# Feed-forward tail: VectorE turns the gated middle of the last chunk, where TensorE turned it before

## The chip, the cores and the metric

The kernel runs on one core of one Trainium2 chip. The metric is the device time of one execution in microseconds (us). Engines are named TensorE (PE in the rows; PEld is its weight load), VectorE (DVE), ScalarE (ACT), GpSimd (POOL) and SyncE (SP, which here only issues DMAs).

## The reference, cut to what matters

The program is a stack of two transformer blocks for 256 tokens of width 1024. Four times in it, under the names `ffa0`, `ffb0`, `ffa1` and `ffb1`, the same feed-forward is computed:

```python
def swiglu(x, w_gate_up, w_down):
    g, u = jnp.split(x @ w_gate_up, 2, axis=-1)
    return (jax.nn.silu(g) * u) @ w_down

h = h + FFN_RES_SCALE * swiglu(rms_norm(h, ffa_norm[i]), ffa_w_gate_up[i], ffa_w_down[i])
```

`w_gate_up` is 1024 x 5632 and `w_down` is 2816 x 1024. What the product `silu(g) * u` gives (the gated middle, 256 tokens x 2816) has to be turned, columns onto partitions, before it can be multiplied by `w_down`. The change concerns that turning alone; the arithmetic stays the same.

## The kernel before

All weights come through one stream of units of 1 MB (128 x 2048 floats) in the order of use. SyncE loads unit u into `raw`, a ring of three slots, as soon as VectorE has finished with unit u-3 there. Each unit is split into two parts so that three products give float32 precision: ScalarE writes the high part `w_hi` (`split_hi`, L272), and VectorE writes the low part `w_lo` as the difference (`split_lo`, L277). ScalarE and VectorE run `LEAD` = 2 units ahead of TensorE. Every product is then three matmuls (L310, L311, L312): high by high, high by low, low by high.

A feed-forward walks over 11 chunks (`NFC`) of 256 middle columns. For chunk c TensorE makes gate and up side by side (two units, `tensor_up_half`), ScalarE takes silu of the gate (L668), VectorE multiplies by up (`both`, L705) and leaves the gated middle in `mid`, two tiles t of 128 tokens. Two chunks later TensorE multiplies the turned middle by the chunk's unit of `w_down` (`tensor_down_half`, once for each half of the 1024 output columns, 12 matmuls each). Before that, ScalarE copies the turned middle into its high part `a_hi` (`hi`, L676) and VectorE takes the low part `a_lo` (`lo`, L712).

There are two ways to turn the middle. For chunks 0 to 9 VectorE does it: `vector_back` (L628) issues 16 stream transposes of 32 x 128 elements, four for each quarter of the token rows, from `mid` into `turned`, a double buffer in `arena`. For chunk 10, the last, TensorE does it: `tensor_back` issues four 128 x 128 transposes (L315) into PSUM bank `BACK`, behind the products of chunk 8 with `w_down` and ahead of those of chunk 9.

What follows the last up-projection is called the tail here. The units are counted from the feed-forward's first: 28 and 29 are gate and up of chunk 10, and 30, 31 and 32 are `w_down` of chunks 8, 9 and 10; 33 to 36 belong to the next stage. TensorE's order in the tail is: chunk 8 (24 matmuls), the four transposes, first half of chunk 9 (12 matmuls), first half of chunk 10 (12), second half of chunk 9 (12), transposes for the next stage's input (`hand`), second half of chunk 10. Before chunk 10's first half it calls `take_down`, which waits for `w_hi` and `w_lo` of unit 32 and for `a_hi` and `a_lo` of chunk 10. The order on every engine is written out by hand in the four functions below, and each engine runs its queue in that order; semaphores that count finished instructions tie the engines together.

Of the kernel before, what the change touches and what calls it, by code (L numbers as in the profile page):

```python
# [16 lines left out]
P = 128  # L17
T, D = 256, 1024
NT, KC = T // P, D // P
BLK, UB = 512, 4  # L20
FF, FC = 2816, 256
NFC = FF // FC
# [120 lines left out]
def build(nc, a, stop=None):  # L143
    with ExitStack() as ctx:
# [3 lines left out]
        def sem(name):  # L148
            return ctx.enter_context(nc.semaphore(name))


        pe_done, act_done = Signal(sem("pe_done")), Signal(sem("act_done"))
        dve_done, pool_done = Signal(sem("dve_done")), Signal(sem("pool_done"))
# [21 lines left out]
        mid = sb("mid", [NT, BLK])  # L175
# [7 lines left out]
        arena = sb("arena", [17408])  # L183
        banks = ctx.enter_context(nc.psum_tensor("banks", [P, 8, BLK], F32))
        bank = [banks[:, b, :] for b in range(8)]
        ACC, BACK = (0, 1, 2, 3), 6

        def gu(c):

# [40 lines left out]
        first, at = {}, 0  # L230
# [83 lines left out]
        def transpose_to(pe, out, src):  # L314
            return pe.transpose(out, src, ident[0:src.shape[0], 0:src.shape[0]])  # L315
# [242 lines left out]
        def ffn_up(n, c):  # L558
            return first[n] + (2 * c if c < 2 else 3 * c - 2)
# [36 lines left out]

        turned = view(12896, 2, 2, T)

        def turned_by_tensor(c):

            return c == NFC - 1

        def back_at(c):
            if turned_by_tensor(c):
                return bank[BACK][:, :].rearrange("p (f t) -> p f t", f=2)
            return turned[:, c % 2, :, :]

        def tensor_back(pe, key, c):
            pe.wait_ge(*dve_done["mid", key, c, 0])
            pe.wait_ge(*dve_done["mid", key, c, 1])  # L610
            b = c % 2
            for f in range(2):
                for t in range(NT):
                    at = f * T + t * P
                    last = transpose_to(pe, bank[BACK][:, at:at + P], mid[:, t, b * FC + f * P:b * FC + (f + 1) * P])
            last.then_inc(*pe_done.mark("back", key, c))

        def vector_back(dve, key, c, quarters):

            b = c % 2  # L620
            for q in quarters:
                if q == 0:
                    dve.wait_ge(*dve_done["mid", key, c, 1])
                rows = slice(q * BLOCK, (q + 1) * BLOCK)
                src = mid[rows, :, b * FC:(b + 1) * FC].rearrange("p t (f o j) -> p t f o j", f=2, j=BLOCK)
                for o in range(P // BLOCK):
                    dst = turned[o * BLOCK:(o + 1) * BLOCK, b, :, :].rearrange("p f (t o i) -> p t f o i", t=NT, i=BLOCK)
                    last = dve.transpose(dst[:, :, :, q, :], src[:, :, :, o, :])  # L628
            last.then_inc(*dve_done.mark("back", key, c))

        def tensor_ffn(pe, n, prev, hand):
            def ready(k):
                (wait_first(pe, k) if n == "ffa0" else wait_lift(pe, n, k))

            tensor_up_half(pe, n, 0, 0, first[n], lambda: tensor_normed(pe, n, prev, 1), ready)
            if n in CROSSED:
                tensor_up_half(pe, n, 1, 0, first[n] + 1)
                tensor_up_half(pe, n, 0, 1, first[n] + 2, None, ready)
                tensor_up_half(pe, n, 1, 1, first[n] + 3)
            else:  # L640
                tensor_up_half(pe, n, 0, 1, first[n] + 1, None, ready)
                tensor_up_half(pe, n, 1, 0, first[n] + 2)
                tensor_up_half(pe, n, 1, 1, first[n] + 3)
            for c in range(2, NFC):
                def free(t, c=c):
                    pe.wait_ge(*dve_done["mid", n, 0 if c == 2 else c - 1, t])
                tensor_up_half(pe, n, c, 0, ffn_up(n, c), free=free)
                tensor_up_half(pe, n, c, 1, ffn_up(n, c) + 1)
                take_down(pe, n, c - 2)
                for half in range(2):  # L650
                    tensor_down_half(pe, n, c - 2, half)
                pe_done.also("used", ffn_down(n, c - 2))
            tensor_back(pe, n, NFC - 1)
            for half in range(2):
                for c in (NFC - 2, NFC - 1):
                    if half == 0:
                        take_down(pe, n, c)
                    tensor_down_half(pe, n, c, half)
                    if half == 1:
                        pe_done.also("used", ffn_down(n, c))  # L660
                    if half == 1 and c == NFC - 2:
                        hand()

        def scalar_ffn(act, n, prev, hand):
            def silu(c):
                for t in range(NT):
                    act.wait_ge(*pe_done["up", n, c, t])
                    act.activation(gated[:, 2 * (c % 2) + t, :], bank[gu(c)[t]][:, 0:FC], ACT.Silu,  # L668
                                   scale=rstd(t)).then_inc(*act_done.mark("silu", n, c, t))

            def hi(c):
                b = c % 2
                act.wait_ge(*(pe_done if turned_by_tensor(c) else dve_done)["back", n, c])
                if c >= 2:
                    act.wait_ge(*pe_done["down", n, c - 2, 1])
                act.activation(a_hi[:, 2 * b:2 * b + 2, :], back_at(c),  # L676
                               ACT.Copy).then_inc(*act_done.mark("a_hi", n, c))

            if n != "ffa0":
                split_hi(act, ffn_up(n, 0) + LEAD)  # L680
                scalar_normed(act, n, 1, n, prev)
            else:
                scalar_first_rest(act)
            split_hi(act, first[n] + 1 + LEAD)
            if n not in CROSSED:
                silu(0)
            for c in range(1, NFC):
                split_hi(act, ffn_up(n, c) + LEAD)
                if n in CROSSED and c == 1:
                    silu(0)  # L690
                split_hi(act, ffn_up(n, c) + 1 + LEAD)
                hi(c - 1)
                silu(c)
                if c >= 2:
                    split_hi(act, ffn_down(n, c - 2) + LEAD)
            hi(NFC - 1)
            split_hi(act, ffn_down(n, NFC - 2) + LEAD)
            hand()
            split_hi(act, ffn_down(n, NFC - 1) + LEAD)

        def vector_ffn(dve, n, prev, hand):
            def both(c):
                for t in range(NT):
                    dve.wait_ge(*act_done["silu", n, c, t])
                    dve.scalar_tensor_tensor(mid[:, t, c % 2 * FC:(c % 2 + 1) * FC], bank[gu(c)[t]][:, FC:2 * FC], rstd(t),  # L705
                                             gated[:, 2 * (c % 2) + t, :], ALU.mult,
                                             ALU.mult).then_inc(*dve_done.mark("mid", n, c, t))

            def lo(c):
                b = c % 2  # L710
                dve.wait_ge(*act_done["a_hi", n, c])
                dve.tensor_tensor(a_lo[:, 2 * b:2 * b + 2, :], back_at(c), f32(a_hi[:, 2 * b:2 * b + 2, :]),  # L712
                                  ALU.subtract).then_inc(*dve_done.mark("a_lo", n, c))

            if n != "ffa0":
                split_lo(dve, ffn_up(n, 0) + LEAD)
                vector_normed(dve, n, 1, n)
            else:
                vector_first_rest(dve)
            split_lo(dve, first[n] + 1 + LEAD)  # L720
            if n not in CROSSED:
                both(0)
            for c in range(1, NFC):
                if n not in CROSSED or c > 1:
                    vector_back(dve, n, c - 1, (0, 1))
                split_lo(dve, ffn_up(n, c) + LEAD)
                if n in CROSSED and c == 1:
                    both(0)
                    vector_back(dve, n, 0, (0, 1))
                vector_back(dve, n, c - 1, (2, 3))  # L730
                split_lo(dve, ffn_up(n, c) + 1 + LEAD)
                lo(c - 1)
                both(c)
                if c >= 2:
                    split_lo(dve, ffn_down(n, c - 2) + LEAD)
            lo(NFC - 1)
            split_lo(dve, ffn_down(n, NFC - 2) + LEAD)
            vector_acc_to_h(dve, n, n, NFC - 1, 0.5, 0)
            hand()
            vector_acc_to_h(dve, n, n, NFC - 1, 0.5, 1)  # L740
            split_lo(dve, ffn_down(n, NFC - 1) + LEAD)
# [2126 lines left out]
```

## Time and profile before

| what | value |
|---|---|
| median of 3 runs | 2054.88 us (2054.25 to 2054.99) |
| the profiled execution's own time | 2054.01 us |
| its span, first to last instruction | 2052.2 us |
| TensorE busy | 2034.9 us, 99% of the span |
| VectorE busy | 1541.2 us, 75% |
| ScalarE busy | 1081.9 us, 53% |
| 16-transpose turns on VectorE | 640 instructions, 40 turns |
| transposes of `mid` on TensorE | 16 instructions, 4 turns |

The profiled execution lies 0.87 us below the median; 1.8 us of its time lie outside the span. TensorE is the engine that is nearly always busy, so time is lost or won where TensorE waits or is given less to do. Busy shares are averages over the whole program; the tails come up only four times in it, at about 174 to 192, 454 to 474, 665 to 685 and 976 to 996 us of the span.

### The profile page before, as it was taken

Reading aid. Unit: us, or ns where it says so; the run is one execution under the profiler, and the core shown is the slowest. Engines: PE = TensorE matmul, PEld = TensorE weight load, DVE = VectorE, ACT = ScalarE, POOL = GpSimd, SP = SyncE. Lnnn points to the kernel's source line nnn. Section 1 sums busy time; section 2 is a strip of 40 time slices with the busy share of each in tenths; the row PEclk is TensorE's granted clock in tenths of the full one; section 3 lists DMA queues with packets and bytes.
Section 4 is the critical chain, followed back from the end, with each engine's and each line's share of the span. In section 5 each row is a group of like instructions: output and inputs, shape, how many; then the busy total and the mean of one; then the engine's idle time right before and its main releaser. Section 6 shows DMA issues by size and latency. Waiting matters only on the chain.

```text
span 2052.2 us, 26293 instructions
## 1 busy us (share of the span) xinstructions
PE 2034.9 (99%) x10354; PEld 1710.4 (83%) x10354; DVE 1541.2 (75%) x2455; ACT 1081.9 (53%) x1339; POOL 31.2 (2%) x42
## 2 busy tenths in 40 slices
PE   9999999999999999999999999999999999999998
PEld 7888788888888888888888888888888888888887
DVE  7886668876987567888675755899989857767775
ACT  6445654446444556444557556656566654444443
POOL 0100000000000000000100000000000000000000
PEclk9999999999999999999999999999999999999999
DMA  7654345554555342555554435476699998777773
GB/s 266 220 191 178 124 149 200 190 191 179 199 191 193 145 173 95 200 190 200 190 194 155 172 136 201 145 234 228 226 293 289 294 338 318 297 310 284 275 289 113
DMA packets 96601, 433.75 MB, mean 211 GB/s; under 512 B 7680, under 2 KB 41104, under 8 KB 51936
## 3 DMA queue, kind: packets, MB, share of 16 engines
q1 hardware_dynamic: 95152, 426.50, 58.3%
q0 software_dynamic: 1328, 5.58, 0.8%
q8 instruction: 83, 1.36, 0.3%
q14 instruction: 38, 0.31, 0.0%
HBM read 397.45 MB, written 34.60 MB: 211 GB/s over the span
## 4 chain that ended last, share of the span: by engine, by line
PE 96%; DVE 2%; ACT 1%; issue 1%; DMA 0%; SPq 0%; POOL 0%; POOLq 0%; DVEq 0%; ACTq 0%
PE banks L310 24%; PE banks L312 24%; PE banks L311 24%; PE banks L2377 12%; PE banks L2376 5%; PE banks L315 3%; PE banks L2298 1%; PE banks L971 1%; PE banks L939 1%; PE banks L2379 1%; DVE w_lo L277 1%; PE banks L2134 0%; ACT w_hi L272 0%; DMA h<-in_x 0%; ACT arena L1002 0%
## 5 line engine op out<-in xcount | busy, mean ns | idle before, releaser
L277 DVE TENSOR_TENSOR w_lo<-raw,w_hi 128x2048 fp32r<-128x2048 f32 x336 | 768.8, 2290 | 280.2 <-ACT w_hi L272 279.6
L272 ACT ACTIVATE w_hi<-raw 128x2048 fp32r<-128x2048 f32 x336 | 642.5, 1914 | 490.3 <-PE banks L312 472.8
L310 PE MATMUL banks<-w_hi,x_both 128*128 128x512 f32 (+1 forms) x1584 | 619.5, 391 | 2.5 <-ACT w_hi L272 0.7
L312 PE MATMUL banks<-w_hi,x_both 128*128 128x512 f32 (+1 forms) x1584 | 615.2, 388 | 0.0
L311 PE MATMUL banks<-w_lo,x_both 128*128 128x512 f32 (+1 forms) x1584 | 614.8, 388 | 0.0
L310 PEld LDWEIGHTS banks<-w_hi,x_both 128*128 128x128 f32 x1584 | 297.5, 188 | 65.1 <-issue 1.6
L312 PEld LDWEIGHTS banks<-w_hi,x_both 128*128 128x128 f32 x1584 | 297.4, 188 | 61.7
L311 PEld LDWEIGHTS banks<-w_lo,x_both 128*128 128x128 f32 x1584 | 297.6, 188 | 59.4
L310 PE MATMUL banks<-w_hi,a_both 128*128 128x512 f32 x608 | 239.5, 394 | 0.2 <-DVE a_both L1059 0.2
L312 PE MATMUL banks<-w_hi,a_both 128*128 128x512 f32 x608 | 236.9, 390 | 0.0
L311 PE MATMUL banks<-w_lo,a_both 128*128 128x512 f32 x608 | 236.7, 389 | 0.0
L628 DVE STREAM_TRANSPOSE arena<-mid 32x128 f32<-32x128 f32 x640 | 193.5, 302 | 9.1
L2377 PE MATMUL banks<-x_both,w_hi 128*128 128x512 f32 x512 | 193.6, 401 | 0.0
L2377 PE MATMUL banks<-a_both,w_hi 128*128 128x512 f32 x512 | 184.6, 395 | 0.0
L2376 PE MATMUL banks<-a_both,w_lo 128*128 128x256 f32 x512 | 142.6, 279 | 0.0
L312 PEld LDWEIGHTS banks<-w_hi,a_both 128*128 128x128 f32 x608 | 114.1, 188 | 24.0
L310 PEld LDWEIGHTS banks<-w_hi,a_both 128*128 128x128 f32 x608 | 114.2, 188 | 22.9 <-DVE a_both L1059 0.4
L311 PEld LDWEIGHTS banks<-w_lo,a_both 128*128 128x128 f32 x608 | 114.2, 188 | 22.7
L2377 PEld LDWEIGHTS banks<-a_both,w_hi 128*128 128x128 f32 x512 | 96.1, 188 | 22.9
L2376 PE MATMUL banks<-x_both,w_lo 128*128 128x256 f32 x384 | 107.3, 279 | 0.0
L2377 PEld LDWEIGHTS banks<-x_both,w_hi 128*128 128x128 f32 x512 | 96.2, 188 | 11.5
L2376 PEld LDWEIGHTS banks<-a_both,w_lo 128*128 128x128 f32 x512 | 96.5, 188 | 0.0
(221 smaller groups left out, 1715.5 us busy)
## 6 DMA issues: line engine op xcount, KB each, us to landing
raw<-in_w SPq DMA_DIRECT2D x338, 1024.0 KB, 4.8
parked_t<-arena SPq DMA_DIRECT2D x32, 512.0 KB, 9.5
arena<-parked_t SPq DMA_DIRECT2D x8, 2048.0 KB, 9.9
arena<-parked_a SPq DMA_DIRECT2D x32, 512.0 KB, 5.8
parked_a<-one_i SPq DMA_DIRECT2D x21, 512.0 KB, 8.2
parked_a<-mid SPq DMA_DIRECT2D x11, 512.0 KB, 7.7
raw<-in_w SPq DMA_DIRECT2D x8, 256.0 KB, 6.0
one_i<-in_alibi POOLq DMA_DIRECT2D x1, 1024.0 KB, 5.2
```

What stands on the lines that cost most here:

```text
L272: act.activation(w_hi[:, u % RING, :, :], raw[:, u % RING, :, :], ACT.Copy).then_inc(*act_done.mark("w_hi", u))
L277: e.tensor_tensor(w_lo[:, u % RING, :, :], raw[:, u % RING, :, :], f32(w_hi[:, u % RING, :, :]), ALU.subtract).then_inc(*dve_done.mark("w_ ...
L310: pe.matmul(out, hi, w_hi[:, s, b, 0:width], start=start, stop=False)
L311: pe.matmul(out, hi, w_lo[:, s, b, 0:width], start=False, stop=False)
L312: return pe.matmul(out, lo, w_hi[:, s, b, 0:width], start=False, stop=stop)
L315: return pe.transpose(out, src, ident[0:src.shape[0], 0:src.shape[0]])
L628: last = dve.transpose(dst[:, :, :, q, :], src[:, :, :, o, :])
L939: last = pe.matmul(bank[b][:, j * nk:(j + 1) * nk], self.q(h0 + j, n), self.k(h0 + j)[:, k0:k0 + nk], start=True, stop=not self.masks)
L971: last = pe.matmul(bank[b][:, (j if self.wide else 0) * P:(j + 1 if self.wide else 1) * P], self.v(rh + j, tile), ext[:, r % 2, (j * len(t ...
L2298: last = pe.matmul(bank[banks[j // 4]][:, j % 4 * P:(j % 4 + 1) * P], hot_i[:, slot, j // 2, :, j % 2], hot_j[:, slot, 1 + k, j // 2, :, j ...
L2376: pe.matmul(out[:, 0:T], w_lo[:, s, k // 2, at:at + P], hi, start=False, stop=False)
L2377: last = pe.matmul(out[:, :], w_hi[:, s, k // 2, at:at + P], both, start=k == 0, stop=k == KC - 1)
```

## The change

`tensor_back`, the four transposes of chunk 10 on TensorE, is taken out with its PSUM bank. `back_at` now always names `turned`, so that ScalarE's `hi` and VectorE's `lo` read chunk 10 from SBUF like every other chunk. VectorE calls `vector_back` for chunk 10 with all four quarters, right behind `both(10)` and ahead of `split_lo` of unit 32.

```diff
-        def turned_by_tensor(c):
-            return c == NFC - 1
         def back_at(c):
-            if turned_by_tensor(c):
-                return bank[BACK][:, :].rearrange("p (f t) -> p f t", f=2)
             return turned[:, c % 2, :, :]
-        def tensor_back(pe, key, c):
-            pe.wait_ge(*dve_done["mid", key, c, 0])
-            pe.wait_ge(*dve_done["mid", key, c, 1])
-            b = c % 2
-            for f in range(2):
-                for t in range(NT):
-                    at = f * T + t * P
-                    last = transpose_to(pe, bank[BACK][:, at:at + P], mid[:, t, b * FC + f * P:b * FC + (f + 1) * P])
-            last.then_inc(*pe_done.mark("back", key, c))
...
                 pe_done.also("used", ffn_down(n, c - 2))
-            tensor_back(pe, n, NFC - 1)
             for half in range(2):
...
-                act.wait_ge(*(pe_done if turned_by_tensor(c) else dve_done)["back", n, c])
+                act.wait_ge(*dve_done["back", n, c])
...
                 lo(c - 1)
                 both(c)
+                if c == NFC - 1:
+                    vector_back(dve, n, c, range(4))
                 if c >= 2:
                     split_lo(dve, ffn_down(n, c - 2) + LEAD)
             lo(NFC - 1)
```

VectorE's order in the tail of `ffa0` before, from the low part of unit 31 on (`mid` is the gated middle, `w_lo` a low part of weights, `a_both` the turned middle's parts, `h` the sum that the next stage reads):

```order
L277 TENSOR_TENSOR w_lo<-raw,w_hi 128x2048 [waits act_done]
L712 TENSOR_TENSOR a_both<-arena,a_both 128x2x256 [waits act_done]
L705 SCALAR_TENSOR_TENSOR mid<-banks,small,gated 128x256 [waits act_done] x2
L277 TENSOR_TENSOR w_lo<-raw,w_hi 128x2048 [waits act_done]
L712 TENSOR_TENSOR a_both<-banks,a_both 128x2x256 [waits act_done]
L277 TENSOR_TENSOR w_lo<-raw,w_hi 128x2048 [waits act_done]
L747 SCALAR_TENSOR_TENSOR h<-banks,h 128x512 [waits pe_done]
```

The second L277 here is unit 32 and the second L712 is `a_lo` of chunk 10. The same place in the changed kernel, whose line numbers are smaller by 15 to 17 in this part:

```order
L277 TENSOR_TENSOR w_lo<-raw,w_hi 128x2048 [waits act_done]
L695 TENSOR_TENSOR a_both<-arena,a_both 128x2x256 [waits act_done]
L688 SCALAR_TENSOR_TENSOR mid<-banks,small,gated 128x256 [waits act_done] x2
L612 STREAM_TRANSPOSE arena<-mid 32x2x2x32 [waits dve_done]
L612 STREAM_TRANSPOSE arena<-mid 32x2x2x32 x15
L277 TENSOR_TENSOR w_lo<-raw,w_hi 128x2048 [waits act_done]
L695 TENSOR_TENSOR a_both<-arena,a_both 128x2x256 [waits act_done]
L277 TENSOR_TENSOR w_lo<-raw,w_hi 128x2048 [waits act_done]
L732 SCALAR_TENSOR_TENSOR h<-banks,h 128x512 [waits pe_done]
```

The 16 stream transposes now stand between the gated middle and unit 32's low part, and so ahead of `a_lo` of chunk 10 as well. On TensorE the difference in the same tail is this, between the last matmuls of chunk 8 and the first of chunk 9:

```order
 L311 MATMUL banks<-w_lo,a_both 128x512
 L312 MATMUL banks<-w_hi,a_both 128x512
-L315 MATMUL banks<-consts_sb,mid 128x128 [waits dve_done]
-L315 MATMUL banks<-consts_sb,mid 128x128 x3
 L310 MATMUL banks<-w_hi,a_both 128x512 [waits act_done,dve_done]
 L311 MATMUL banks<-w_lo,a_both 128x512
```

The four transposes are gone and nothing else moved on TensorE; ScalarE and SyncE keep their orders.

## Rows read from the trace of the kernel before

**Rows 1.** The page: busy time, share of the span and instructions of each engine.

```profile
PE 2034.9 (99%) x10354; PEld 1710.4 (83%) x10354; DVE 1541.2 (75%) x2455; ACT 1081.9 (53%) x1339; POOL 31.2 (2%) x42
```

**Rows 2.** Waits of PE, longest first: us in total, times, longest.

```profile
PE banks L315 <- DMA consts_sb<-in_consts: 2.7, 1, 2.7
PE banks L939 <- ACT arena L1002: 1.3, 1, 1.3
```

**Rows 3.** Timeline of DVE, first tail: start, us, line, shapes, [idle before <-releaser].

```profile
174.85 0.48 DVE L705 SCALAR_TENSOR_TENSOR mid<-banks,small,gated 128x256 f32<-128x256 f32 x1 [0.65 <-ACT gated L668]
176.65 2.29 DVE L277 TENSOR_TENSOR w_lo<-raw,w_hi 128x2048 fp32r<-128x2048 f32 x1 [1.32 <-ACT w_hi L272]
180.85 0.69 DVE L712 TENSOR_TENSOR a_both<-banks,a_both 128x512 fp32r<-128x512 f32 x1 [1.91 <-ACT a_both L676]
...
185.72 1.29 DVE L747 SCALAR_TENSOR_TENSOR h<-banks,h 128x512 f32<-128x512 f32 x2 [0.77 <-PE banks L312]
```

**Rows 4.** Timeline of PE, first tail, around the four transposes.

```profile
178.90 0.39 PE L310 MATMUL banks<-w_hi,a_both 128*128 128x512 f32 x1
...
179.35 0.39 PE L312 MATMUL banks<-w_hi,a_both 128*128 128x512 f32 x1
179.59 0.60 PE L315 MATMUL banks<-consts_sb,mid 128*128 128x128 f32 x4
179.94 0.48 PE L310 MATMUL banks<-w_hi,a_both 128*128 128x512 f32 x1
180.25 0.40 PE L311 MATMUL banks<-w_lo,a_both 128*128 128x512 f32 x1
...
182.79 0.39 PE L310 MATMUL banks<-w_hi,a_both 128*128 128x512 f32 x1
183.02 0.39 PE L311 MATMUL banks<-w_lo,a_both 128*128 128x512 f32 x1
```

**Rows 5.** Timeline of ACT, first tail.

```profile
174.71 1.91 ACT L272 ACTIVATE w_hi<-raw 128x2048 fp32r<-128x2048 f32 x1
180.22 0.60 ACT L676 ACTIVATE a_both<-banks 128x512 fp32r<-128x512 f32 x1 [3.60 <-PE banks L315]
...
190.32 3.73 ACT L272 ACTIVATE w_hi<-raw 128x2048 fp32r<-128x2048 f32 x2
```

**Rows 6.** Timeline of DVE in ffa1, chunk 0, turned in one piece.

```profile
519.08 0.48 DVE L705 SCALAR_TENSOR_TENSOR mid<-banks,small,gated 128x256 f32<-128x256 f32 x1 [1.25 <-ACT gated L668]
519.60 5.07 DVE L628 STREAM_TRANSPOSE arena<-mid 32x128 f32<-32x128 f32 x16
524.70 2.29 DVE L277 TENSOR_TENSOR w_lo<-raw,w_hi 128x2048 fp32r<-128x2048 f32 x1
526.91 0.68 DVE L712 TENSOR_TENSOR a_both<-arena,a_both 128x512 fp32r<-128x512 f32 x1
```

**Rows 7.** Timeline of all engines at the start, a wait of PE on DVE.

```profile
8.78 0.69 DVE L298 TENSOR_TENSOR w_lo<-raw,w_hi 128x512 fp32r<-128x512 f32 x1 [0.78 <-ACT w_hi L292]
...
9.58 0.19 PEld L310 LDWEIGHTS banks<-w_hi,x_both 128*128 128x128 f32 x1 [0.38 <-issue]
9.61 0.47 PE L310 MATMUL banks<-w_hi,x_both 128*128 128x512 f32 x1
...
9.92 0.40 PE L311 MATMUL banks<-w_lo,x_both 128*128 128x512 f32 x1
```

**Rows 8.** Waits of DVE: the row of a_lo of the last chunk.

```profile
DVE a_both L712 <- ACT a_both L676: 7.6, 4, 1.9
```

**Rows 9.** A load's issue in the first tail (timeline of SP), and all loads' landing (DMA view).

```profile
178.97 0.33 SPq L264 DMA_DIRECT2D raw<-in_w  x1
...
raw<-in_w SPq DMA_DIRECT2D x338, 1024.0 KB, 4.8
```

**Rows 10.** Busy by window behind PE's 1.3 us wait: PE, PEld, DVE, ACT, POOL, PEclk, DMA.

```profile
235.66:238.00 2.34, 2.14 (x17) 1.88 (x18) 2.20 (x13) 1.85 (x9) 0.00 (x0) 1.00 1.02 431
```

More of the change, by code:

```diff
@@ L185, in build @@
         bank = [banks[:, b, :] for b in range(8)]
-        ACC, BACK = (0, 1, 2, 3), 6
+        ACC = (0, 1, 2, 3)
         def gu(c):
```

## The prediction

> **What bounds the kernel now.** I read the page first. TensorE is busy for 99% of the span and VectorE for 75% [rows 1], so a change counts by what it does to the moments at which TensorE can start. Then the waits of TensorE: the longest is 2.7 us, for the first constants, and the longest in the body is 1.3 us, once [rows 2]. There is hardly any slack in which a delay could vanish, and no wait of a tail is in that list: before the change TensorE does not stop in a tail at all. So I went to the timelines of VectorE, TensorE and ScalarE in the first tail, to see by how much each operand is early. The one that matters is the operand of chunk 10, because its turning is what the change moves.
>
> In the tail of `ffa0`, VectorE finishes the gated middle of chunk 10 at 174.85 + 0.48 = 175.33, idles 1.32 us for ScalarE, writes `w_lo` of unit 32 from 176.65 to 178.94, idles 1.91 us for `a_hi`, and writes `a_lo` from 180.85 to 181.54 [rows 3]. TensorE needs that `a_lo` for the first matmul of chunk 10's first half, which starts at 182.79 [rows 4]. `a_lo` is 1.25 us early, and that is all the slack there is. The other three tails are alike: the wait of 1.91 us ahead of `a_lo` comes four times, 7.6 us in all, longest 1.9 [rows 8].
>
> **The change part by part.**
>
> *What TensorE loses.* The last matmul of chunk 8 starts at 179.35, the four transposes at 179.59, the first two matmuls of chunk 9 at 179.94 and 180.25 [rows 4]. Without transposes the matmuls follow one another as they do just ahead: two steps from 178.90 to 179.35, 0.225 us each [rows 4]; over the longer stream I take 0.227. Chunk 9 would then begin at 179.58 and its second matmul at 179.81, against 180.25: the transposes cost 0.44 us of TensorE's time. After 12 matmuls of 0.227 us TensorE would stand before chunk 10 at 179.58 + 2.72 = 182.30, where it stood at 182.79 before (0.05 us of that difference is the slightly slower pace behind the transposes).
>
> *What VectorE gains.* 16 stream transposes stand behind the gated middle, then the low part of unit 32, then `a_lo`. Exactly this sequence is in the trace: in `ffa1`, whose chunk 0 is turned in one piece, the second half of the gated middle starts at 519.08, the 16 transposes at 519.60 (5.07 us), `w_lo` at 524.70 and `a_lo` at 526.91, ending at 527.59 [rows 6]. From the start of the gated middle's second half to the end of `a_lo` that is 8.51 us. In the tail the sequence starts at 174.85, so `a_lo` ends at 174.85 + 8.51 = 183.36, 1.82 us later than before, and later than TensorE comes.
>
> Two other operands could stretch it. `w_hi` of unit 32 is done at 174.71 + 1.91 = 176.62 [rows 5], long before VectorE comes to its low part at 180.47. `a_hi` waits for the last stream transpose, at 180.44, and takes 0.60 us [rows 5], so it is there at about 181.1, ahead of `a_lo`'s start at 182.68. Neither adds anything. The idle 1.32 and 1.91 us of VectorE hide 3.2 us of the 5.1 us of transposes; the rest, and not the whole, is the delay of 1.82.
>
> The row shows `a_lo` starting 0.08 us before the end of `w_lo` (526.91 against 524.70 + 2.29) [rows 6]. The Trainium skill, "VectorE: DVE Perf Modes", section "The DRAIN you can't avoid", says that the next operation does not start until the pipe is empty. By that rule each tail would be 0.08 us longer and the result about 0.3 us higher; the measurement decides, and the sum goes by the row.
>
> *How TensorE resumes.* After a wait on VectorE at the start of the program, `w_lo` ends at 9.47, the weight load starts at 9.58, the matmul at 9.61 and the next matmul at 9.92, 0.31 us behind instead of 0.227 [rows 7]. So the guarded matmul starts 0.14 us behind `a_lo`, at 183.50, and the second at 183.81. TensorE waits 183.50 - 182.30 = 1.20 us. The trace has no wait at this place; bounds for the release are nothing (183.36) and the whole 0.38 us of idle that the row at the start has (183.74). I take 0.14, from the nearest row.
>
> *Per tail.* Second matmul of chunk 10 at 183.81 instead of 183.02 [rows 4]: +0.79 us. With the bounds of the release it is +0.65 to +1.03. What TensorE saves by the transposes is contained in it: 1.20 us of wait plus 0.08 of slower resumption, less 0.49.
>
> *What is late behind it.* VectorE's next work is the low part of unit 33, which then ends about 185.6; the sum into `h` that follows waits for TensorE (it had been idle for 0.77 us at 185.72 [rows 3]) and moves with TensorE to 186.5, so nothing new is late. `hi` sits in front of `split_hi` of unit 33 on ScalarE, which slips from 180.72 to about 181.0 and still ends before VectorE wants it. On SyncE's queue the load of unit 35 waits for unit 32's low part: it was issued at 178.97, right behind 178.94 [rows 9], and now goes out at about 182.8. With the median landing of 4.8 us [rows 9] it is there at 187.6. ScalarE takes it up second in the pair of splits that starts at 190.32, so not before 192.1 [rows 5]. 4.5 us cover it; cost nothing.
>
> *The sum.* Four tails at +0.79 are +3.1 us: 2054.01 becomes 2057.1 for the profiled execution, which is 0.87 below the median; the median goes from 2054.88 to **2058.0**. That is +0.15%, inside the 0.2% (4.1 us) that a measurement of this kernel can tell from no change. By the bounds of the release alone it is 2057.5 to 2059.0.
>
> **The rivals.**
>
> *Cover holds.* VectorE has 25% of the span free, TensorE 1% [rows 1]; moving work from the one to the other pays, and the transposes disappear in VectorE's 3.2 idle us. Then TensorE gains 0.49 us per tail, 2.0 in all: 2052.9. The Trainium skill, "Perfetto Trace Analysis", section "Identifying the Most-Contended Engine", says to optimize the engine with the highest occupancy first, and would come out here. Against it: the new `a_lo` would have to end by 182.16, while rows 3 and 6 put it at 183.36; the transposes would need 1.2 us less than the 5.07 of their twin. Chance 0.05.
>
> *The clock falls.* A wait of 1.20 us in each tail could let TensorE's clock drop from 2.4 to 1.2 GHz. The 12 matmuls behind it would take 0.227 us more each: 4 x 2.7 = 10.9 us on top, 2068.9, clearly slower. It decides as soon as two matmuls per tail run at the lower level (0.45 us, where 0.24 suffice to pass 2059.0). The Trainium skill, "TensorE: Matmul & The Clock Gate", section "Why this matters for your kernels", warns of idle gaps between bursts of matmuls for this reason. Against it: behind the 1.3 us wait in the body the granted clock is 1.00, which is 2.4 GHz [rows 2, 10], and that wait is longer than the new one. Chance 0.05.
>
> *The late load.* If unit 35 landed more than 9.3 us after its issue, ScalarE and with it TensorE would wait for it; at 10.5 us this adds 1.2 us per tail, 4.8 in all, 2062.8. Against it stands the median of 4.8. Chance 0.04.
>
> *Partly absorbed.* TensorE's next wait behind a tail could shrink by what the tail lost. The waits in the list are released by ScalarE and VectorE, which follow TensorE and shift with it [rows 2]; at half the loss the time is 2056.4. Chance 0.06.
>
> **How the numbers follow.** The forecast has 0.80. The median of runs may itself be off by the 0.7 us between the runs shown, and the release by its bounds; so about a tenth of the forecast's chance lies above 2059.0. Slower by over 0.2%: 0.05 + 0.04 + 0.09 = 0.18. Faster by over 0.2% would need 2050.8, which even the full cover does not reach: 0.02. Within 0.2%: 0.80. The range is 2055.8 to 2060.4: the forecast, its bounds and the drift of the runs, the partly absorbed case, and some of a late load; the cover and the clock are left out (0.10).
>
> **What would show it.** In the changed profile TensorE's waits must list the first matmul of a product from `w_hi` and `a_both` (L310), released by VectorE's `a_both` (L695), four times at 1.2 us each. The DVE timeline must show 16 stream transposes of 5.07 us 0.04 us behind the last gated middle, and `a_lo` ending 8.51 us after that middle's start. The granted clock must read 1.00 behind the waits, and ScalarE's second split of the next pair must not wait for a DMA. Waits under 0.5 us would prove the cover right and me wrong; a wait near 1.2 us with a total over 2059 would say that something behind it, the clock or a load, costs more than the wait.

## The result, and the profile after

The changed kernel takes 2058.43 us (median of 20 runs, 2056.98 to 2059.73), the kernel before, measured beside it, 2055.01 us (20 runs, 2053.65 to 2055.87): +3.4 us, ratio 1.0017 with a 95% interval of 1.0010 to 1.0023. Forecast were +3.1 us and 2058.0 us.

The waits of PE in the changed kernel, longest in total first (us in total, times, longest), begin with a row that [rows 2] did not have:

```profile
PE banks L310 <- DVE a_both L695: 4.1, 4, 1.0
PE banks L315 <- DMA consts_sb<-in_consts: 2.7, 1, 2.7
PE banks L315 <- DMA h<-in_x: 1.5, 1, 1.5
PE banks L924 <- ACT arena L987: 1.3, 1, 1.3
```

TensorE now waits four times, about 1.0 us each, at a first matmul of a product with `w_hi` and `a_both`, for VectorE's `a_lo`. Where that is in the first tail, the timeline of DVE shows, in place of [rows 3]:

```profile
176.62 0.48 DVE L688 SCALAR_TENSOR_TENSOR mid<-banks,small,gated 128x256 f32<-128x256 f32 x1 [0.65 <-ACT gated L651]
177.14 5.05 DVE L612 STREAM_TRANSPOSE arena<-mid 32x128 f32<-32x128 f32 x16
182.22 2.29 DVE L277 TENSOR_TENSOR w_lo<-raw,w_hi 128x2048 fp32r<-128x2048 f32 x1
184.43 0.68 DVE L695 TENSOR_TENSOR a_both<-arena,a_both 128x512 fp32r<-128x512 f32 x1
...
188.30 1.29 DVE L732 SCALAR_TENSOR_TENSOR h<-banks,h 128x512 f32<-128x512 f32 x2 [0.98 <-PE banks L312]
```

and the timeline of PE around the wait, in place of [rows 4]; the second fence has the row of the same matmul from each of the other three tails:

```profile
183.62 0.39 PE L311 MATMUL banks<-w_lo,a_both 128*128 128x512 f32 x1
183.85 0.39 PE L312 MATMUL banks<-w_hi,a_both 128*128 128x512 f32 x1
185.26 0.47 PE L310 MATMUL banks<-w_hi,a_both 128*128 128x512 f32 x1 [1.03 <-DVE a_both L695]
185.56 0.39 PE L311 MATMUL banks<-w_lo,a_both 128*128 128x512 f32 x1
```

```profile
466.37 0.47 PE L310 MATMUL banks<-w_hi,a_both 128*128 128x512 f32 x1 [1.02 <-DVE a_both L695]
677.97 0.47 PE L310 MATMUL banks<-w_hi,a_both 128*128 128x512 f32 x1 [1.02 <-DVE a_both L695]
990.07 0.47 PE L310 MATMUL banks<-w_hi,a_both 128*128 128x512 f32 x1 [1.02 <-DVE a_both L695]
```

The reader is to see three things. VectorE goes through the turn, the low part and `a_lo` without a gap: its two idle stretches of [rows 3] are gone, and it still ends late, at 184.43 + 0.68 = 185.11. TensorE would have gone on at 183.85 + 0.227 = 184.08 and goes on at 185.26, so the wait from start to start is 1.18 us (the 1.03 of the row is shorter because a matmul counts as busy for 0.39 us while the next may start after 0.227). And the next matmul follows at 185.56, 0.30 us later, as in [rows 7].

**One marker for all kernels.** The first tail starts 1.77 us later in this execution than in that of before (176.62 against 174.85), so clock times of two traces cannot be compared. The cause lies in the program's start, which the change does not touch; the timeline of PE there (the kernel before had 0.66 and 1.26 us in these two places, and a wait of 1.01 for `h`):

```profile
7.83 1.11 PE L315 MATMUL banks<-consts_sb,h 128*128 128x128 f32 x4 [1.49 <-DMA h<-in_x]
8.73 2.34 PE L315 MATMUL banks<-consts_sb 128*128 128x128 f32 x10
```

In the traces of the experiments below the first tail starts 0.95 to 1.88 us later than in that of before, also where the change is not in the kernel; what sets it is not shown. The later tails start 2.57, 3.37 and 4.22 us later than in the trace of before (457.74 against 455.17, 669.33 against 665.96, 981.43 against 977.21): each tail loses about 0.8 us more, and nothing in between gives it back. The late start and the four tails are together the 5.0 us by which the span grew, from 2052.2 to 2057.2, while the medians differ by 3.4. So I measure each tail from the start of the second half of the gated middle to the second matmul of chunk 10. Before, that is 183.02 - 174.85 = 8.17 us [rows 3, 4]; after, 185.56 - 176.62 = 8.94, +0.77 us; the other three tails give +0.79, +0.79 and +0.77.

**What did not happen.** The granted clock in the windows behind the four waits (columns: length, then PE, PEld, DVE, ACT, POOL busy, then the clock, the DMA share, GB/s):

```profile
185.26:188.00 2.74, 2.74 (x12) 2.27 (x13) 2.06 (x1) 0.00 (x0) 0.00 (x0) 1.00 0.81 290
466.37:469.00 2.63, 2.63 (x12) 2.19 (x13) 2.05 (x1) 0.00 (x0) 0.00 (x0) 1.00 0.81 280
677.97:681.00 3.03, 3.03 (x13) 2.51 (x14) 2.05 (x1) 0.00 (x0) 0.00 (x0) 1.00 0.90 311
990.07:993.00 2.93, 2.93 (x13) 2.42 (x14) 2.05 (x1) 0.00 (x0) 0.00 (x0) 1.00 0.89 257
```

It is 1.00, the level of 2.4 GHz, in each, and from the second matmul behind each wait on the matmuls step by 0.23 us. The timeline of ACT in the first tail, in place of [rows 5], and under it SyncE's next two loads:

```profile
182.22 0.63 ACT L659 ACTIVATE a_both<-arena 128x512 fp32r<-128x512 f32 x1 [3.83 <-DVE arena L612]
182.76 1.90 ACT L272 ACTIVATE w_hi<-raw 128x2048 fp32r<-128x2048 f32 x1
...
192.90 3.73 ACT L272 ACTIVATE w_hi<-raw 128x2048 fp32r<-128x2048 f32 x2
```

```profile
184.54 3.13 SPq L264 DMA_DIRECT2D raw<-in_w  x2
```

`a_hi` is done at 182.85, 1.6 us before VectorE uses it. The two splits from 192.90 on follow one another without a wait for a DMA, although the DMA share behind the wait is now 0.81 (in the kernel before 0.11, from 182.79 to 185.50): the load of unit 35 went out late, at 184.54, and was still early enough.

### The profile page after: what moved, and what is told of

The parts are those of the page before. It is cut to its first block, busy times and chain, and to the rows that moved or that the text cites. A ratio compares the mean times of both kernels' runs of the same rounds, so it can differ in the third digit from the quotient of the medians.

```text
span 2057.2 us, 26321 instructions
## 1 busy us (share of the span) xinstructions
PE 2035.3 (99%) x10338; PEld 1710.8 (83%) x10338; DVE 1559.8 (76%) x2519; ACT 1081.6 (53%) x1339; POOL 31.1 (2%) x42
## 4 chain that ended last, share of the span: by engine, by line
PE 94%; DVE 3%; ACT 1%; issue 1%; DMA 0%; SPq 0%; POOL 0%; POOLq 0%; DVEq 0%; ACTq 0%
PE banks L310 23%; PE banks L312 23%; PE banks L311 23%; PE banks L2362 12%; PE banks L2361 5%; PE banks L315 3%; PE banks L2283 1%; PE banks L956 1%; PE banks L924 1%; DVE w_lo L277 1%; DVE arena L612 1%; PE banks L2364 1%; PE banks L2119 0%; ACT w_hi L272 0%; DMA h<-in_x 0%
## 5 line engine op out<-in xcount | busy, mean ns | idle before, releaser
L277 DVE TENSOR_TENSOR w_lo<-raw,w_hi 128x2048 fp32r<-128x2048 f32 x336 | 768.6, 2290 | 270.5 <-ACT w_hi L272 269.8
L612 DVE STREAM_TRANSPOSE arena<-mid 32x128 f32<-32x128 f32 x704 | 212.9, 302 | 10.1
```

The costliest lines, as they stand in the source:

```text
L277: e.tensor_tensor(w_lo[:, u % RING, :, :], raw[:, u % RING, :, :], f32(w_hi[:, u % RING, :, :]), ALU.subtract).then_inc(*dve_done.mark("w_ ...
```

## The experiments

Each experiment is compared with the kernel before, run on the same chip. "Marker" is the stretch defined above, in the first tail; the times from which it is taken stand beside it.

| kernel | first tail, from, to | marker, us | against 8.17 | times 4 | median against before, us | ratio, 95% interval |
|---|---|---|---|---|---|---|
| the change | 176.62 to 185.56 | 8.94 | +0.77 | +3.1 | +3.42 | 1.0017 (1.0010 to 1.0023) |
| both turn | 175.80 to 184.75 | 8.95 | +0.78 | +3.1 | +3.60 | 1.0018 (1.0008 to 1.0027) |
| none turns | 176.73 to 184.41 | 7.68 | -0.49 | -2.0 | -1.30 | 0.9995 (0.9986 to 1.0004) |
| w_lo and a_lo in parts | 175.84 to 183.51 | 7.67 | -0.50 | -2.0 | -1.89 | 0.9990 (0.9981 to 0.9999) |
| w_lo alone in parts | 176.06 to 183.94 | 7.88 | -0.29 | -1.2 | -0.84 | 0.9995 (0.9986 to 1.0004) |
| four more transposes | 176.10 to 186.33 | 10.23 | +2.06 | +8.2 | +11.36 | 1.0054 (1.0039 to 1.0069) |
| turn behind w_lo | 176.39 to 187.54 | 11.15 | +2.98 | +11.9 | +15.85 | 1.0074 (1.0061 to 1.0088) |
| turn done twice | 176.58 to 190.86 | 14.28 | +6.11 | +24.4 | +32.75 | 1.0155 (1.0140 to 1.0171) |

The marker ends at the second matmul behind the wait, so it holds the wait and little of what a slower clock costs after it: 0.26 us in the last two kernels, where the second matmul of the first tail already comes 0.57 and 0.56 us behind the first instead of 0.31.

**Both engines turn.** In the kernel before:

```diff
                 both(c)
+                if c == NFC - 1:
+                    vector_back(dve, n, c, range(4))
                 if c >= 2:
```

> The kernel before, with the 16 stream transposes of the last chunk added on VectorE at the place where the change has them, into a buffer that nobody reads; TensorE keeps its four transposes. Theory (the loss is set by the end of a_lo on VectorE, whatever TensorE does ahead of it): a_lo ends 8.51 us after the start of the last gated middle, as in the changed kernel, so TensorE resumes at the same moment and the four extra transposes cost nothing; +0.8 us per tail, +3.2 us in all, the same as the changed kernel, with a wait of about 0.7 us start to start at the first matmul of the last chunk where the changed kernel has 1.18. Rival (TensorE's work adds up, the price of a turn on TensorE is saved whatever VectorE does): 0.49 us per tail more than the changed kernel, +5.2 us over before.

Measured: +3.60 us, as much as the change. The start of the marker in the timeline of DVE, and the timeline of PE at the wait, first tail:

```profile
175.80 0.48 DVE L705 SCALAR_TENSOR_TENSOR mid<-banks,small,gated 128x256 f32<-128x256 f32 x1 [0.65 <-ACT gated L668]
```

```profile
184.44 0.47 PE L310 MATMUL banks<-w_hi,a_both 128*128 128x512 f32 x1 [0.53 <-DVE a_both L712]
184.75 0.40 PE L311 MATMUL banks<-w_lo,a_both 128*128 128x512 f32 x1
```

The wait is 0.53 instead of 1.03 us, and the matmul behind it comes at the same distance from the gated middle (184.75 - 175.80 = 8.95). TensorE spends the time that it would have waited on its four transposes. Taking them away is worth nothing once VectorE is late; the price of the change is VectorE's chain alone. The rival's +5.2 us is still inside the interval of the medians (+1.6 to +5.5), but the trace leaves no room for it: it needs 1.3 us per tail, and the marker shows 0.78.

**None turns.** Chunk 10's product is left with the turned middle of chunk 8. In the changed kernel:

```diff
-                act.wait_ge(*dve_done["back", n, c])
+                act.wait_ge(*dve_done["back", n, min(c, NFC - 2)])
...
-                if c == NFC - 1:
-                    vector_back(dve, n, c, range(4))
```

> The changed kernel without the turning of the last chunk: neither engine turns it, the last chunk's product uses what chunk 8 left in the buffer. This is the half of the change that takes work off TensorE, alone. Theory: no wait at the last chunk, TensorE runs 0.49 us per tail less, -2.0 us against before (-0.1%). Rival (TensorE was not the bound in the tail, the next stage's operand is): no difference from before. If the delay of the changed kernel came from somewhere else than the 16 stream transposes, the loss of 3.4 us would still be there.

Measured: -1.30 us; by the interval alone no difference cannot be excluded. The trace decides; the marker's start on DVE, and PE around the first matmul of chunk 10 (184.19):

```profile
176.73 0.48 DVE L688 SCALAR_TENSOR_TENSOR mid<-banks,small,gated 128x256 f32<-128x256 f32 x1 [0.65 <-ACT gated L651]
```

```profile
183.96 0.39 PE L312 MATMUL banks<-w_hi,a_both 128*128 128x512 f32 x1
184.19 0.39 PE L310 MATMUL banks<-w_hi,a_both 128*128 128x512 f32 x1
184.41 0.39 PE L311 MATMUL banks<-w_lo,a_both 128*128 128x512 f32 x1
```

No wait for `a_both` at chunk 10 is left, and the marker is 0.49 us shorter in the first tail and 0.47 to 0.49 in the others, the figure that [rows 4] gave. So TensorE was the bound in the tail, its four transposes cost 0.49 us, and the loss of the change is not in anything else that it touched.

**The turn behind the low part.** In the changed kernel:

```diff
-                if c == NFC - 1:
-                    vector_back(dve, n, c, range(4))
                 if c >= 2:
                     split_lo(dve, ffn_down(n, c - 2) + LEAD)
+                if c == NFC - 1:
+                    vector_back(dve, n, c, range(4))
```

> The changed kernel with the 16 stream transposes put behind the low part of unit 32 instead of ahead of it. Theory (the chain middle, turn, high part, low part to TensorE counts): the low part of unit 32 is back at its old time, the transposes start at about 178.9 instead of 175.4 on the clock of the trace of before, ScalarE's copy of 0.6 us is no longer covered, a_lo ends about 2.0 us later, and TensorE waits about 3.2 us per tail: +2.8 us per tail, +11.2 us in all (+0.5%). Rival (what costs is that the low part of unit 32 and with it the load of unit 35 came 3.8 us later): both are at their old time, so the loss is gone and the time is that of before or 2.0 us less.

Measured: +15.85 us. The rival is out: with unit 32's low part and the load behind it back at their old place, the loss is more than four times as large. But it is 4.6 us more than the theory gave. The timeline of PE in the first tail:

```profile
183.61 0.39 PE L312 MATMUL banks<-w_hi,a_both 128*128 128x512 f32 x1
186.97 0.77 PE L310 MATMUL banks<-w_hi,a_both 128*128 128x512 f32 x1 [2.97 <-DVE a_both L695]
187.54 0.63 PE L311 MATMUL banks<-w_lo,a_both 128*128 128x512 f32 x1
187.97 0.63 PE L312 MATMUL banks<-w_hi,a_both 128*128 128x512 f32 x1
```

The wait is the expected one, 186.97 - 183.84 = 3.13 us from start to start (3.2 were forecast). Behind it the matmuls step by 0.43 instead of 0.227 us, and the windows behind the four waits show why:

```profile
186.97:191.00 4.03, 4.03 (x10) 3.16 (x11) 2.29 (x1) 0.93 (x1) 0.00 (x0) 0.50 0.00 0
472.86:476.00 3.14, 3.14 (x8) 2.49 (x9) 2.18 (x1) 0.93 (x1) 0.00 (x0) 0.51 0.02 5
688.02:692.00 3.98, 3.98 (x11) 3.18 (x12) 2.29 (x1) 0.93 (x1) 0.00 (x0) 0.58 0.00 0
1003.57:1007.00 3.43, 3.43 (x15) 2.83 (x16) 2.46 (x2) 0.93 (x1) 0.00 (x0) 1.00 0.00 0
```

Behind three of the four waits the granted clock is at 0.50, the level of 1.2 GHz, for all or most of the window. Behind the fourth it is 1.00, and there the marker is 10.89 us, +2.72: four times that, 10.9 us, is near the 11.2 of the theory. The prediction's second rival, which the change itself stays clear of, is real where the wait is 2 us longer.

**Low part and `a_lo` in parts.** The first half of chunk 10 uses blocks 0 and 2 of unit 32 only. In the changed kernel, with `split_lo_part` writing every second block, `lo_part` writing one of the two parts of `a_lo`, and TensorE waiting for each part where it first uses it (VectorE's order alone is shown):

```diff
...
-                if c >= 2:
+                if c == NFC - 1:
+                    split_lo_part(dve, ffn_down(n, c), 0)
+                elif c >= 2:
                     split_lo(dve, ffn_down(n, c - 2) + LEAD)
-            lo(NFC - 1)
+            lo_part(NFC - 1, 0)
+            lo_part(NFC - 1, 1)
+            split_lo_part(dve, ffn_down(n, NFC - 1), 1)
             split_lo(dve, ffn_down(n, NFC - 2) + LEAD)
```

> The changed kernel, with the low part of unit 32 written in two instructions: the two blocks that the first half of the last chunk uses ahead of a_lo, the two others behind it; a_lo itself is written in two parts too, and TensorE waits for each part where it first uses it. Theory (TensorE waits for the end of VectorE's chain): about 1.1 us of the 2.2 us of w_lo and 0.35 us of a_lo leave the chain, the first part of a_lo is ready about 0.15 us before TensorE comes, the wait is gone and what is left is the 0.49 us per tail that TensorE saves: -2.0 us against before (-0.1%). With 0.3 us of wait left it would be no difference from before. Rival (the loss is not in this wait but behind it, in a slower clock or a late load): still about +3 us.

Measured: 2052.98 us, -1.89 us (by the interval -3.9 to -0.2), faster than both kernels. The timeline of PE, and then that of DVE, in the first tail (L318 to L320 are the three matmuls of a product here):

```profile
183.06 0.39 PE L320 MATMUL banks<-w_hi,a_both 128*128 128x512 f32 x1
183.29 0.39 PE L318 MATMUL banks<-w_hi,a_both 128*128 128x512 f32 x1
183.51 0.39 PE L319 MATMUL banks<-w_lo,a_both 128*128 128x512 f32 x1
```

```profile
176.35 5.05 DVE L629 STREAM_TRANSPOSE arena<-mid 32x128 f32<-32x128 f32 x16
181.43 1.22 DVE L284 TENSOR_TENSOR w_lo<-raw,w_hi 128x1024 fp32r<-128x1024 f32 x1
182.58 0.75 DVE L712 TENSOR_TENSOR a_both<-arena,a_both 128x256 fp32r<-128x256 f32 x2
```

The turn takes the same 5.05 us as in the change. Only what stood between it and the first use got shorter, `w_lo` from 2.29 to 1.22 us ahead of `a_lo`, and TensorE passes into chunk 10 (183.29) without a gap. What is left is the gain of the empty TensorE slot.

**Low part alone in parts.** As above, with `lo(NFC - 1)` in one piece, for which TensorE waits ahead of chunk 10 (the difference from the version in parts, on VectorE alone):

```diff
...
-            lo_part(NFC - 1, 0)
-            lo_part(NFC - 1, 1)
+            lo(NFC - 1)
```

> The version with the low part of unit 32 in two halves, but a_lo in one piece. Theory: a_lo ends about 0.27 us later than its first part did, TensorE waits about 0.1 us and resumes 0.08 us slower, so of the 0.49 us per tail about 0.2 are lost: -1.2 us against before, between the version with both in parts (-1.9) and before. Rival (the parts of a_lo do nothing, the halves of w_lo did it all): -1.9 us again and no wait.

Measured: -0.84 us; by its interval not to be told from no change, nor from -1.2 or -1.9. The timeline of PE shows the difference that the medians do not:

```profile
183.28 0.39 PE L320 MATMUL banks<-w_hi,a_both 128*128 128x512 f32 x1
183.63 0.47 PE L318 MATMUL banks<-w_hi,a_both 128*128 128x512 f32 x1
183.94 0.39 PE L319 MATMUL banks<-w_lo,a_both 128*128 128x512 f32 x1
```

The step into chunk 10 is 0.35 instead of 0.227 us, a wait of 0.12, and the step behind it 0.31 instead of 0.227: 0.2 us lost, as expected. No idle time stands in the row, because the gap is shorter than the overlap of two matmuls; such a wait is seen in the steps only.

**More transposes.** The changed kernel with four more stream transposes ahead of the 16, and with 16 more (`range(4)` in place of `range(1)`), into the other half of `turned`, which the added last argument names:

```diff
                 if c == NFC - 1:
+                    vector_back(dve, n, c, range(1), 1)
                     vector_back(dve, n, c, range(4))
```

> The changed kernel with four more stream transposes (one quarter of the last chunk, into a buffer that nobody reads) ahead of its 16. Theory: VectorE's chain is 1.27 us longer (four of 0.317 us), TensorE's wait at the last chunk grows from 1.18 to 2.45 us, +2.07 us per tail, +8.3 us against before, with the granted clock at 1.00 behind each wait. If the clock falls already behind a wait of this length, as it did behind three of the four waits of 3.1 us in the run with the transposes behind the low part, matmuls behind it step by 0.43 instead of 0.23 us and each tail in which that happens costs 1.6 to 2.8 us more: up to +19 us.

> The changed kernel with the turn done twice (16 more stream transposes into a buffer that nobody reads, ahead of its 16). Theory of the chain alone: 5.08 us more per tail, wait 6.3 us, +5.9 us per tail, +23.5 us against before. With the clock falling behind every wait of this length, at the price of 2.8 us that the first tail of the earlier run showed: +8.7 us per tail, +35 us. If the clock fell in three tails for another reason than the wait, it would not fall in all four here.

Measured: +11.36 and +32.75 us. With four more the wait is 2.30 to 2.31 us by the row and 2.47 from start to start in every tail (2.45 had been expected); windows behind the four waits:

```profile
186.03:189.00 2.97, 2.97 (x13) 2.49 (x14) 2.05 (x1) 0.00 (x0) 0.00 (x0) 1.00 0.95 306
468.43:472.00 3.57, 3.57 (x9) 2.86 (x10) 2.05 (x1) 0.00 (x0) 0.00 (x0) 0.54 0.94 303
682.92:687.00 4.08, 4.08 (x11) 3.19 (x12) 2.06 (x1) 0.00 (x0) 0.00 (x0) 0.61 0.86 293
997.89:1002.00 4.11, 4.11 (x11) 3.31 (x12) 2.06 (x1) 0.00 (x0) 0.00 (x0) 0.59 0.86 295
```

With 16 more the wait is 6.1 us by the row, and the windows are:

```profile
190.30:194.00 3.70, 3.70 (x10) 2.96 (x11) 2.05 (x1) 0.00 (x0) 0.00 (x0) 0.59 0.90 299
477.90:482.00 4.10, 4.07 (x10) 3.23 (x11) 2.09 (x1) 0.00 (x0) 0.00 (x0) 0.50 0.88 306
697.20:701.00 3.80, 3.76 (x9) 3.05 (x10) 2.09 (x1) 0.00 (x0) 0.00 (x0) 0.50 0.88 300
1016.60:1020.00 3.40, 3.38 (x8) 2.72 (x9) 2.07 (x1) 0.00 (x0) 0.00 (x0) 0.50 0.86 306
```

The clock fell at or behind three of four waits in the first, at all four in the second. Each transpose ahead of `a_lo` costs its own length in every tail, which is the theory's dose; the clock comes on top: 11.36 - 8.2 = 3.2 us and, without the 0.26 us per tail that the marker already holds of it, 32.75 - 23.4 = 9.4 us, the latter 2.3 us per tail. The traces bear it out. From the end of the marker to the last matmul of chunk 10 the change takes 8.62 to 8.65 us; with 16 more transposes it is 9.81, 11.00, 10.56 and 11.24, which with the 0.26 us in each marker is 9.1 us in all. With four more it is 8.61, 10.24, 10.27 and 9.92, 4.7 us in all; that traced run, at 2068.42 us, was the slowest of its four, so the 3.2 us of the median need not stand for three falls.

## Why the prediction was right

The time came out where the sum put it (+3.42 against +3.1 us), and the trace bears out the terms one by one.

- *VectorE's chain.* Forecast 8.51 us from the gated middle to the end of `a_lo`, taken from the twin in `ffa1` [rows 6]; measured 185.11 - 176.62 = 8.49. The same sequence elsewhere in the trace priced the moved one to 0.02 us; 16 times the transposes' mean of 0.302 us would have been 4.83 us where the sequence has 5.07.
- *TensorE's arrival.* Forecast 0.49 us earlier without the transposes; the kernel in which nobody turns shows 0.49.
- *Release and resumption.* Forecast 0.14 us from `a_lo` to the matmul and 0.31 to the next; measured 185.26 - 185.11 = 0.15 and 0.30. The wait: forecast 1.20, measured 1.18. The row from which the 0.14 came names `issue`, and not VectorE, as what ended the pause [rows 7]; that it was a release by VectorE was read from the times alone, and the changed kernel's rows bear it out.
- *Per tail and in all.* Forecast +0.79, measured +0.77 to +0.79 by the marker in the four tails. The 0.3 us that the medians show above four times 0.77 is within the interval (+2.1 to +4.7 us).
- *The drain.* The Trainium skill's rule in "VectorE: DVE Perf Modes", section "The DRAIN you can't avoid", would have `a_lo` start at the end of `w_lo`, 182.22 + 2.29 = 184.51; it started at 184.43. The same section adds that a next operation that is not held starts earlier, which the prediction left out; the trace agrees with that, by the same 0.08 us as in [rows 6], and the sum by rows was the right one.
- *Cover holds.* Wrong for the change as it stands, for the reason given: VectorE's idle stretches ahead of `a_lo` take up 3.2 of the 5.1 us of transposes, and the 1.82 us that are left are more than the 1.25 by which `a_lo` was early. The version in parts shows that the rival's -2.0 us is there to be had (-0.50 us per tail by the marker) once the chain is shortened by more than the 1.2 us that it lacked.
- *The clock.* Wrong for the change (1.00 behind all four waits), right as a mechanism. Its price was overrated a little: 2.7 us per tail were forecast, 2.3 is the mean behind waits of 6.1 us.
- *The late load.* Wrong: SyncE's load of unit 35 went out at 184.54, right behind the end of unit 32's low part at 184.51, and nobody waited for it, and putting the low part back to its old place made the kernel slower, not faster.
- *Partly absorbed.* Wrong: the whole loss arrives in the median, and in the trace it grows by about 0.8 us from tail to tail.

## What to carry to other kernels

Moving work from a busy engine to a less busy one pays only if the operand that the busy engine needs next still comes in time. Follow that one operand's chain in the timeline: set the moved work (here 5.1 us) against the idle stretches ahead of the operand (3.2 us) and then against the time by which it is early (1.25 us, less the 0.49 by which the busy engine now comes sooner), not against the idle share. Where the same sequence already runs elsewhere in the program, measure it there. When a chain is late by a little, look for what in it the first consumer does not need yet: writing half of `w_lo` and `a_lo` later turned +3.4 into -1.9 us.

## What the runs showed of the hardware that was not expected

How near the clock's fall was. Behind four waits of 1.18 us the granted clock stayed at 1.00; at or behind four waits of 2.47 us it fell to the level of 1.2 GHz three times, at four of 3.13 us three times, at four of 6.3 us four times, and the same wait in the same run could go either way. The Trainium skill, "TensorE: Matmul & The Clock Gate", section "Why this matters for your kernels", warns of idle gaps between bursts of matmuls. These runs agree that such a gap costs the clock, but here it fell at gaps shorter than the page warns of (2.31 us of idle time by the row). They also put a price on one: 0.43 instead of 0.227 us per matmul for as long as the clock is down. What decides between two equal waits stays open here.
